# The second slot of the memory's key projection, in front of the delta net's key products

### What is the reference?

```python
# delta net, per direction, head and chunk
diff = gc[..., :, None] - gc[..., None, :]
lmask = jnp.where(incl, jnp.exp(jnp.where(incl, diff, 0.0)), 0.0)
kb = k * beta[..., None]
a = jnp.where(strict, jnp.einsum('bhnld,bhnsd->bhnls', kb, k) * lmask, 0.0)
t = lax.linalg.triangular_solve(a + eye, jnp.broadcast_to(eye, a.shape),
                                left_side=True, lower=True, unit_diagonal=True)
attn = jnp.where(incl, jnp.einsum('bhnld,bhnsd->bhnls', q, k) * lmask, 0.0)
...
# memory attention: 256 x 1024 times 1024 x 2048, keys in the first half, values in the second
kk, vv = jnp.split(mem_n @ w_kv, 2, axis=-1)
```

### What does the change do?

Where slot xk 1 stands on TensorE, and what follows on ScalarE.

On TensorE the product of slot `("xk", 1)` moves from behind the key products `kk` and `kq` to a place in front of them, behind the decay rows `gl`. On ScalarE the conversion of the following slot, `("xv", 0)`, moves with it: it stood behind the two exponentials of the decay matrices (`gdx_ready`) and now stands in front of them. The copies of both key slots out of PSUM stay where they were. VectorE's program is the same, line for line.

```diff
                         filled(m, ("gl", t, d, z))
+            gemm_T(("xk", 1), hT)
             copied(pe, *[("gqT", t, q) for t in range(T) for q in range(2)], *[("gkT", t, d) for t in range(T) for d in range(2)])
...
             GROUPS = [(t, d, z) for t in range(T) for d in range(2) for z in range(2)]
-            gemm_T(("xk", 1), hT)
             gemm_cols(("xv", 0), hT)
...
             def memory_k(i):
-                weights_hi()
                 for g in range(2):
                     copy_out(("xk", i, g), xk_T[:, i, g * BANK:(g + 1) * BANK], BANK)
...
+            weights_hi()
             memory_k(0)
...
                     copy_out(("gkT", t, d), gd_kbT[:, t, d, :, :], 384, shape=3)
+            weights_hi()
             for t in range(T):
                 act.wait_ge(ev("gdd_ready"), t + 1)
```

### Where does the old version spend its time?

How to read it: one execution, slowest core, us unless ns; L and a number is a source line. 1 busy time by engine, 2 the same in 40 slices (tenths; PEclk the granted TensorE clock), 3 DMA queues, 4 the chain that set the end, 5 groups by cost and what they waited for, 6 DMA issues and landing times.

```text
span 1281.5 us, 19857 instructions
## 1 busy us (share of the span) xinstructions
PE 1150.2 (90%) x7960; PEld 1048.9 (82%) x7960; DVE 845.2 (66%) x1287; ACT 590.0 (46%) x788; POOL 55.8 (4%) x133
## 2 busy tenths in 40 slices
PE   5999999899999999898598877799995979999996
PEld 5768999898779999898476677789975969999885
DVE  5877867678696778677746648845536754755444
ACT  5765763346656844252434513242221623766432
POOL 3000000100000003214000000000000000000000
PEclk9999999999999999898689658799985989999998
DMA  8645443656454545753324101120010513666552
GB/s 268 174 130 149 132 132 104 215 157 193 132 161 137 149 116 148 192 181 94 110 81 142 41 1 66 51 82 1 2 66 33 182 66 99 198 174 189 188 189 82
DMA packets 71915, 160.44 MB, mean 125 GB/s; under 512 B 5797, under 2 KB 11104, under 8 KB 71824
## 3 DMA queue, kind: packets, MB, share of 16 engines
q1 hardware_dynamic: 68736, 151.05, 38.7%
q0 software_dynamic: 2832, 8.06, 2.3%
q10 hardware_dynamic: 256, 0.08, 0.0%
HBM read 158.11 MB, written 1.05 MB: 124 GB/s over the span
## 4 chain that ended last, share of the span: by engine, by line
PE 66%; DVE 23%; ACT 4%; issue 4%; DMA 2%; ACTq 0%; DVEq 0%
PE psum L432 16%; PE psum L434 15%; PE psum L433 15%; DVE ring_lo L1132 5%; PE psum L983 2%; DMA ring<-in_w_branch 2%; PE psum L968 2%; PE psum L981 2%; DVE arena L1523 1%; ACT ring_hi L1911 1%; DVE arena L1482 1%; PE psum L1054 1%; ACT arena L1930 1%; PE psum L670 1%; DVE arena L1484 1%
## 5 line engine op out<-in xcount | busy, mean ns | idle before, releaser
L1132 DVE TENSOR_TENSOR ring_lo<-ring,ring_hi 128x1024 fp32r<-128x1024 f32 (+5 forms) x292 | 342.5, 1195 | 220.1 <-ACT ring_hi L1911 216.4
L1911 ACT ACTIVATE ring_hi<-ring 128x1024 fp32r<-128x1024 f32 (+5 forms) x292 | 296.2, 1033 | 326.6 <-PE psum L434 300.2
L432 PE MATMUL psum<-hT,ring_hi 128*128 128x256 f32 x1032 | 294.5, 285 | 2.4 <-DVE ring_lo L1132 1.5
L434 PE MATMUL psum<-hT,ring_lo 128*128 128x256 f32 x1032 | 291.7, 283 | 0.0
L433 PE MATMUL psum<-hT,ring_hi 128*128 128x256 f32 x1032 | 291.5, 283 | 0.0
L432 PEld LDWEIGHTS psum<-hT,ring_hi 128*128 128x128 f32 x1032 | 196.9, 191 | 4.9 <-issue 3.8
L434 PEld LDWEIGHTS psum<-hT,ring_lo 128*128 128x128 f32 x1032 | 197.0, 191 | 0.0
L433 PEld LDWEIGHTS psum<-hT,ring_hi 128*128 128x128 f32 x1032 | 196.9, 191 | 0.0
L432 PE MATMUL psum<-ring_hi,hT 128*128 128x512 f32 (+4 forms) x416 | 161.4, 388 | 23.5 <-DVE ring_lo L1132 23.3
L433 PE MATMUL psum<-ring_lo,hT 128*128 128x512 f32 (+4 forms) x416 | 157.2, 378 | 0.0
L434 PE MATMUL psum<-ring_hi,hT 128*128 128x512 f32 (+4 forms) x416 | 157.1, 378 | 0.0
(11 more groups left out here) (430 smaller groups left out, 1620.3 us busy)
## 6 DMA issues: line engine op xcount, KB each, us to landing
ring<-in_w_in SPq DMA_DIRECT2D x120, 512.0 KB, 3.6
ring<-in_w_ff SPq DMA_DIRECT2D x64, 512.0 KB, 3.5
ring<-in_w_branch SPq DMA_DIRECT2D x24, 512.0 KB, 3.9
ring<-in_w_out SPq DMA_DIRECT2D x24, 512.0 KB, 3.6
ring<-in_w_xkv SPq DMA_DIRECT2D x16, 512.0 KB, 3.5
ring<-in_w_in SPq DMA_DIRECT2D x8, 528.0 KB, 3.7
ring<-in_w_xq SPq DMA_DIRECT2D x8, 512.0 KB, 3.4
ring<-in_w_xo SPq DMA_DIRECT2D x8, 512.0 KB, 3.2
```

The source lines that it names most:

```text
L432: mm(b, lhs[0], rhs[0], start=start, stop=False, **how)
L434: return mm(b, lhs[1], rhs[0], start=False, stop=stop, **how)
L1132: V.tensor_tensor(chunk_view(ring_lo, RAW, c), chunk_view(ring, RAW, c), plain(chunk_view(ring_hi, RING_HI, c)), ALU.subtract).then_inc(ev ...
L1911: AC(chunk_view(ring_hi, RING_HI, c), chunk_view(ring, RAW, c), ACT.Copy).then_inc(ev("whi_ready"), 1)
```

### How fast was the old version?

| what | value |
|---|---|
| median of three runs | 1277.76 us (1275.69 to 1281.51) |
| the profiled execution | 1283.27 us |
| its span | 1281.5 us |
| PE (matmul) busy | 1150.2 us, 90% |
| DVE (VectorE) busy | 845.2 us, 66% |
| ACT (ScalarE) busy | 590.0 us, 46% |
| mean granted TensorE clock | 0.927 of full speed |

### What happened to the run time?

Run time went up by 0.55%.

The changed kernel took 1286.74 us (median of six runs, 1286.06 to 1291.19) against 1278.9 us for the kernel before beside it (six runs, 1275.69 to 1281.51). The ratio is 1.0055, with a 95% interval of 1.0036 to 1.0075.

What follows compares the result with a forecast made beforehand. VectorE's chain was taken to set the pace until the key products are multiplied, then TensorE; the later end of slot xv 0 moves everything behind it, about +8 us in sum, giving 1285.8 us, between 1281.0 and 1289.5.

Steps and rivals of the forecast that it cites:

- The start of slot xk 1: TensorE behind the decay rows: slot xk 1 starts about 802 us, takes about 13.5 us instead of 11.6, ends near 815.6.
- The late exponentials: ScalarE converts xv 0 before the exponentials, so VectorE's multiplications begin near 818.3 us instead of 807.58, then take 17.4 us as before.
- Slot xv 0: TensorE's product starts near 837 us, takes 11.7 us plus about 2 after a pause, ends near 850.5 instead of 842.7.
- The saving on VectorE: VectorE saves some 4 us of waiting between low parts, already contained in the sum of about +8 us.
- The way to the other side: If exponentials were not held up, xv 0 starts near 826 us, ends near 838.5, for 1274 us; ScalarE's order speaks against it.

### Why was the prediction right: the exponentials wait behind the conversion?

**Main cause.** The changed kernel took 1286.74 us against 1278.9 us, because ScalarE's conversion of slot xv 0 was put in front of the two exponentials of the delta net, and the last of its four chunks needs a buffer that TensorE gives back only at the end of slot xk 1. VectorE sat idle for 10.37 us before its mask multiplications, and everything up to the inverse followed. The proof is the kernel with TensorE's move alone and the conversion left behind the exponentials: this wait is gone and it took 1277.28 us against 1281.45 us for the kernel before on the same chip (ratio 0.9975). With the delay alone, made by eight filler copies on ScalarE and TensorE's order as before, the kernel took 1292.47 us against the same 1281.45 us.

**The start of slot xk 1.** The prediction said that the moved product would not start right behind the decay rows but at about 802 us, when VectorE has read two of the eight PSUM banks. It started at 800.78 us in an execution that reached the stage 1.32 us earlier than the trace before, so at 802.1 us in that frame. It was given about 13.5 us, because the clock had dropped there before; it took 13.1 us, its first 3.12 us at a granted clock of 0.52 and the rest at 0.98, against 11.8 us before.

**The late exponentials.** Forecast were mask multiplications from about 818.3 us; in the frame of the trace before they started at 817.9 us. Their chain was taken to be as long as before, 17.36 us, and it was 17.34 us.

**Slot xv 0.** The prediction gave it 11.7 us at full clock and about 2 us more behind the pause, and an end near 850.5 us, 7.8 us later than before. This is the term that was mis-sized. The 11.7 us are the length of a window of 56 matmuls, from 831.20 to 842.90 us; the slot's own 48 took 11.08 us before (831.40 to 842.48). After the change they took 12.60 us, 1.5 us more and not 2, and the inverse began 6.74 us later (measured from the same point of VectorE's program ahead of the stage), not 7.8 us. At the end of the inverse the difference was still 6.73 us.

**The whole time.** That the forecast of 1285.8 us came within 0.9 us of the measured 1286.74 us is in part luck. It added 8 us, 1.1 us more than this stage gave, to a median of 1277.76 us of three runs, 1.1 us less than the 1278.9 us of the six runs beside the changed kernel. The medians differ by 7.8 us; the 1.1 us that the stage does not give are within the spread of the runs, of which the kernel before shows 5.8 us. For the same reason it is only likely that the loss is over 0.5%: the ratio is 1.0055, and its interval reaches down to 1.0036.

**The saving on VectorE.** The prediction counted some 4 us of waits between the low parts of slot xv 0 as saved, but within its sum. They are gone: before the change, the four took from 824.94 to 833.99 us; after it they took 4.63 us together. TensorE starts with the first of the four, so the saving shortens nothing on its path here.

**The way to the other side.** The prediction named a time of about 1274 us, some 4 us below the kernel before, if the exponentials were not held up. With TensorE's move alone the medians show 4.2 us (1277.28 against 1281.45 us; 0.9 to 5.4 us by the interval), and in the trace the inverse begins 2.95 us earlier. So the idea of filling TensorE's wait for VectorE is sound, and the companion move on ScalarE turned a gain of about 3 to 4 us into a loss of about 7 to 8 us.

**The clock.** These windows of the changed kernel show how slot xv 0 comes out of TensorE's pause of 6.65 us. Behind the stretch and its length stand the busy times of PE, PEld, DVE, ACT and POOL with their counts, then the granted clock, the DMA share and GB/s:

```profile
835.30:838.40 3.10, 3.10 (x7) 2.47 (x8) 3.10 (x3) 0.00 (x0) 0.00 (x0) 0.50 0.00 0
838.70:847.90 9.20, 9.20 (x41) 7.45 (x40) 6.17 (x8) 3.19 (x3) 0.00 (x0) 1.00 0.51 167
```

The granted clock is 0.50 in the first stretch and 1.00 in the second: those are the two levels, 1.2 and 2.4 GHz. Matmuls of 512 columns start 0.43 us apart in the first stretch and 0.23 us apart in the second, by the timeline. The Trainium skill, "TensorE: Matmul & The Clock Gate", section "Wait — 56ns, not 53.3ns?", states 426.7 ns and 215.7 ns for back-to-back matmuls of that width. The first agrees; for the second the trace has 230 ns, and the trace decides for this kernel.

This clock cost comes with the faster and with the slower of the kernels that have slot xk 1 in front (12.48 us and 12.60 us for slot xv 0, granted clock 0.89 and 0.87), so it doesn't explain the loss. The Trainium skill, "Trainium Architecture — The Big Picture", section "Inside one NeuronCore", says that the engines run independent streams and stop each other only through semaphores. The waits in this trace fit that, and they show the price here: ScalarE's wait for TensorE, placed ahead of two exponentials that did not need it, held VectorE for 10.37 us.

### What carries over to other kernels?

When work is moved forward on one engine, look at each helper instruction that moves with it on the other engines: one that waits for a buffer which the moved work itself gives back blocks everything written behind it in its engine's program. Put what is ready and on the path (here the exponentials, 1.48 us each) in front of what waits for the moved work. And find where the moved product can really start (a free bank, not the place in the program), and count the clock that it finds there.

### What did the runs show of the hardware?

In the changed kernel, with TensorE's move alone, and with only half of the conversion in front of the exponentials, slot xv 0 stood behind pauses of TensorE of similar length: 6.65, 7.16 and 6.89 us. The same product then took 12.60, 12.48 and 13.69 us, at mean granted clocks of 0.87, 0.89 and 0.80. Without a pause before it, in the kernel before, it took 11.08 us at a granted clock of 1.00. So coming out of a pause cost between 1.4 and 2.6 us, and the size of it differed between these three executions, one of each kernel, by more than 1 us though the pause hardly did.

In the changed kernel a shorter pause, of 3.97 us, stands in front of slot xk 1. The granted clock was still 1.00 in that pause, 0.52 in the first 3.12 us of the slot and 0.98 in the rest, and the slot took 13.12 us. In the kernel before it followed the key products without a pause and took 11.8 us.
